# A transformer kernel's attentions: separate PSUM banks for scores, turned probabilities and outputs in place of one ring of seven

**Profiler page.** The page is one execution under the profiler, slowest core; times in us unless marked ns, Lnnn a source line. Parts: engine busy times, 40 slices in busy tenths (PEclk is TensorE's granted clock), DMA queues, the critical chain, the costliest instruction groups (busy, mean ns, idle before and its releaser), DMA issues. The chain is left out here.

```text
span 3502.7 us, 45916 instructions
## 1 busy us (share of the span) xinstructions
PE 3187.5 (91%) x19092; PEld 2586.3 (74%) x19092; DVE 1855.9 (53%) x3108; ACT 1480.5 (42%) x2404; POOL 0.2 (0%) x4
## 2 busy tenths in 40 slices
PE   7899987699997998999998799999988999978899
PEld 5789976588995666777774367777746788855799
DVE  5648766355865655423357743343464434366655
ACT  5446555154655443313243533232464323253544
POOL 0000000000000000000000000000000000000000
PEclk9999989999998999999999899999999999989899
DMA  6565553256553213444431134444243233231365
GB/s 218 169 206 168 178 159 113 73 175 198 175 168 110 65 61 97 128 137 132 133 96 36 54 114 135 130 134 131 76 145 115 90 96 97 78 95 37 118 184 156
DMA packets 281727, 436.19 MB, mean 125 GB/s; under 512 B 14672, under 2 KB 125520, under 8 KB 281520
## 3 DMA queue, kind: packets, MB, share of 16 engines
q1 hardware_dynamic: 278912, 428.80, 39.6%
q10 hardware_dynamic: 2608, 4.46, 0.4%
HBM read 432.16 MB, written 1.05 MB: 124 GB/s over the span
## 5 line engine op out<-in xcount | busy, mean ns | idle before, releaser
L1736 DVE TENSOR_TENSOR wlo_t<-raw_t,whi_t 128x1024 fp32r<-128x1024 f32 (+2 forms) x640 | 753.0, 1187 | 1190.7 <-ACT whi_t L1086 1190.2
L1086 ACT ACTIVATE whi_t<-raw_t 128x1024 fp32r<-128x1024 f32 (+2 forms) x640 | 652.3, 1027 | 1235.8 <-PE bank L661 1170.9
L659 PE MATMUL bank<-xn_hi,whi_t 128*128 128x256 f32 (+1 forms) x2720 | 923.9, 340 | 85.4 <-DVE wlo_t L1736 29.8
L661 PE MATMUL bank<-xn_hi,wlo_t 128*128 128x256 f32 (+1 forms) x2720 | 904.8, 333 | 0.0
L660 PE MATMUL bank<-xn_lo,whi_t 128*128 128x256 f32 (+1 forms) x2720 | 904.7, 333 | 0.0
L659 PEld LDWEIGHTS bank<-xn_hi,whi_t 128*128 128x128 f32 x2720 | 524.7, 193 | 174.7 <-issue 61.9
L660 PEld LDWEIGHTS bank<-xn_lo,whi_t 128*128 128x128 f32 x2720 | 525.3, 193 | 48.5 <-issue 2.2
L661 PEld LDWEIGHTS bank<-xn_hi,wlo_t 128*128 128x128 f32 x2720 | 524.3, 193 | 49.2
L659 PE MATMUL bank<-mlp_hi,whi_t 128*128 128x512 f32 (+1 forms) x1024 | 375.4, 367 | 0.0
L661 PE MATMUL bank<-mlp_hi,wlo_t 128*128 128x512 f32 (+1 forms) x1024 | 371.5, 363 | 0.0
L660 PE MATMUL bank<-mlp_lo,whi_t 128*128 128x512 f32 (+1 forms) x1024 | 371.4, 363 | 0.0
(11 more groups left out here) (407 smaller groups left out, 4181.6 us busy)
## 6 DMA issues: line engine op xcount, KB each, us to landing
bg_t<-in_w_mod SPq DMA_DIRECT2D x192, 512.0 KB, 3.8
raw_t<-in_w_mlp_in SPq DMA_DIRECT2D x128, 512.0 KB, 3.7
raw_t<-in_w_mlp_out SPq DMA_DIRECT2D x128, 512.0 KB, 4.2
raw_t<-in_ffn_w_up SPq DMA_DIRECT2D x80, 512.0 KB, 4.4
raw_t<-in_gla_w_in SPq DMA_DIRECT2D x48, 512.0 KB, 3.8
raw_t<-in_ffn_w_down SPq DMA_DIRECT2D x44, 512.0 KB, 4.7
raw_t<-in_xattn_wkv SPq DMA_DIRECT2D x32, 512.0 KB, 4.5
raw_t<-in_od_w_in SPq DMA_DIRECT2D x24, 512.0 KB, 3.9
```

Source lines behind the costliest of these rows:

```text
L659: nc.tensor.matmul(out, hi[:, kk - k0, col], x_hi, start=start, stop=False)
L661: ins = nc.tensor.matmul(out, lo[:, kk - k0, col], x_hi, start=False, stop=stop)
L1086: nc.scalar.activation(k.pair[s % NPAIR][0][:, 0:size], k.raw[s % NRAW][:, 0:size], ACT.Copy).then_inc(*k.w_hi.up(s))
L1736: nc.vector.tensor_tensor(lo, k.raw[s % NRAW][:, 0:size], hi.bitcast(F32), ALU.subtract).then_inc(*k.w_lo.up(s))
```

**Timings so far.**

| what | before |
|---|---|
| time, median of 3 | 3500.36 us (3499.62 to 3500.65) |
| profiled execution | 3504.32 us |
| its span in the profile | 3502.7 us |
| TensorE (PE) busy | 3187.5 us, 91% |
| VectorE (DVE) busy | 1855.9 us, 53% |
| ScalarE (ACT) busy | 1480.5 us, 42% |
| mean granted TensorE clock | 0.959 of full speed |

**Task.**

```python
# stack 1, layer 0: causal attention, 8 heads of 64, over 256 tokens (one block)
s = einsum('bhqd,bhkd->bhqk', q, k) * Dh ** -0.5;  s = where(tk <= tq, s, -inf)
out = einsum('bhqk,bhkd->bhqd', softmax(s), v)

# stack 1, both layers: attention to 256 memory rows, 4 heads of 256
s = einsum('bshd,bmhd->bhsm', q, k) * XATTN_HEAD_DIM ** -0.5
o = einsum('bhsm,bmhd->bshd', softmax(s, axis=-1), v)

# stack 2, layer 2 of 4: grouped attention, 16 query heads and 4 key heads of 64;
# context queries see the 256 context keys, latent queries all 512 keys
y_ctx = merge(sdpa(qc, kc, vc));  y_lat = merge(sdpa(ql, k_all, v_all))

# stack 2, every layer: modulation from a vector c, independent of all tokens
mod = silu(c) @ w_mod[i] + b_mod[i]        # 1024 x 6144 for each of 4 layers
```

**Patch.** The score, turn and output banks of an attention are now named: `take` hands out the next of the given banks, in a rotation of their own. Calls of `take` without a list, `turn_mod` among them, still go round all seven, with a counter of their own. The numbers of matmuls, copies and transfers stay as they were.

```diff
 FIVE_BANKS, TWO_BANKS = (0, 1, 2, 3, 4), (5, 6)
+SCORE_BANKS, TURN_BANKS, OUT_BANKS = (0, 1, 2, 3), (4, 5), (6,)
...
                 u = units[i]
-                banks = [take(("scores", tag, i, h)) for h in range(len(u.heads))]
+                banks = [take(("scores", tag, i, h), SCORE_BANKS) for h in range(len(u.heads))]
...
                 u = units[j]
-                banks = [take(("turn", tag, j, h)) for h in range(len(u.heads))]
+                banks = [take(("turn", tag, j, h), TURN_BANKS) for h in range(len(u.heads))]
...
                 u = units[j]
-                bank = take(("out", tag, j))
+                bank = take(("out", tag, j), OUT_BANKS)
```

**Forecast.** ScalarE and VectorE were taken to set the grouped attention's step, with TensorE ahead. Modulation takes add 12 us there and 6 us elsewhere, less 3 for removed waits and 3 for coinciding stalls: 12 us slower, 3512 us, range 3500 to 3527.

**After the run.** Run time went up by 0.83%.

| what | before | after |
|---|---|---|
| time, median of 6 | 3500.99 us | 3531.28 us (3530.28 to 3537.96) |
| ratio, 95% interval | | 1.0083 (1.0072 to 1.0094) |
| profiled execution | 3504.32 us | 3530.28 us |
| its span | 3502.7 us | 3528.6 us |
| mean granted TensorE clock | 0.959 | 0.956 |

The account below looks back on a forecast made before the run.

Parts of the forecast that it names:

- 17 takes of the modulation in the grouped attention: Grouped attention: the modulation's turn takes whichever of all seven banks is next and stalls; some 17 takes give 12 us.
- some 15 in the other three: Causal and two memory attentions: some 15 takes by the modulation, at 0.3 to 0.5 us each, 6 us.
- waits that go away: In the four attentions: banks that come free earlier remove 3 us of waits; at most about 5 us could go.
- stalls that fall together: Over the modulation's takes in the attentions: some stalls coincide, so 3 us come off the summed cost.
- who sets the step: Grouped attention: ScalarE and VectorE pass work to and fro, setting a step of about 3.6 us; TensorE keeps ahead.
- the mechanism, and its three forms: Modulation's takes: output bank costs 1.5 us, turning bank about 1, a bank of the next scores 0.5 to 1.
- the price of a take: Grouped attention, output bank taken at 2573.45: its last reader ends 2.7 us later, so about 1.5 us is lost.
- nothing for the own banks: Four attentions: the sum gave the split banks no added waits, only 3 us of waits removed.
- the second term: Own banks in the attentions: counted only as a gain, 3 us of waits removed.

**Why the loss was forecast and its size was not.**

**The main cause.** The kernel lost 30 us (3500.99 to 3531.28 us) mainly because the modulation's turn, a small piece of foreign work in the attentions, no longer got the oldest PSUM bank. In one ring of seven every take, the modulation's too, gets the bank whose results are oldest. With banks of their own for scores, turning and outputs, the modulation alone still counted round all seven and met banks just filled. TensorE waited 15.9 us for them in the grouped attention, where it had waited for none before. Handing the modulation the oldest score bank instead, with all else of the change in place, brought the kernel to 1.0017 of before (3509.89 against 3503.76 us). Always handing it the output bank made the loss 67 us (3570.41 against 3503.76 us). And keeping the old ring while the modulation takes banks out of turn cost 23 us (3526.36 against 3503.76 us) with no bank set apart at all. The wait for the bank's last reader cannot be left out, since the new result would fall on what is still to be read. The Trainium skill, "PSUM — Partial Sum Buffer", section "PSUM bank collisions raise a hardware error", has TensorE writing and VectorE or ScalarE reading one bank, in the same partitions, at once as an error; no run here shows that, since every take waits.

The smaller cause is the banks set apart themselves. With the modulation on the oldest score bank they still cost something, and the two parts compare like this (us over the kernel before; the medians are each against the kernel before of the same comparison):

| | four attentions | rest of the span | profiled span | median time |
|---|---|---|---|---|
| the change | 30.3 | -4.4 | 25.9 | 30.3 |
| own banks, modulation on the oldest score bank | 12.6 | -4.6 | 8.0 | 6.1 |
| difference, the modulation's takes | 17.7 | 0.2 | 17.9 | 24.2 |

That 30.3 stands twice in the first line is chance: the profiles differ by 25.9 us.

The forecast was: 17 takes of the modulation in the grouped attention, 12 us; some 15 in the other three, 6 us; less 3 us for waits that go away, less 3 us for stalls that fall together; 12 us in all, with a range that ended at 27 us. The direction and the mechanism were right, the size was not.

**Right: who sets the step.** The prediction read that ScalarE and VectorE pass the work to and fro in the grouped attention, that TensorE keeps ahead, and that earlier free banks could win at most 5 us. ScalarE's wait for maxima grew by 20.1 us (46.2 to 66.3), nearly the 20.7 us that the stretch grew: the loss came in where TensorE fell behind these two.

**Right: the mechanism, and its three forms.** The costs of the single takes can be read from how far each put off the exponentials of the next unit, against the kernel before:

| bank that the modulation took | takes | us in all | us each | forecast |
|---|---|---|---|---|
| scores just written | 5 | 2.1 | 0.4 | 0 |
| the pair that the next scores want | 4 | 4.3 | 1.1 | 0.8 |
| turning bank | 4 | 6.6 | 1.7 | 1 |
| output bank | 2 | 5.3 | 2.7 | 1.5 |

By the forecast's prices these fifteen takes come to 10.2 us; they cost 18.3 us, and six of the steps right behind one lost another 0.3 us each. In this reading nearly all of the 20.7 us hang on the takes; by the difference in the table above it is 13.8 us (20.7 less 6.9). The two causes do not simply add up, since both act through the same idle times of TensorE.

**Wrong: the price of a take.** It was worked out on one step, whose next scores are of 256 keys, at full clock, and used for all. There TensorE's scores ended 1.3 us before VectorE began their maxima. Where the next scores are of 512 keys they ended only 0.6 us before:

```profile
2582.21 1.13 PE L700 MATMUL bank<-gk,gq 64*128 64x512 f32 x4 [0.63 <-ACT gprobs L1190]
...
2583.97 1.28 DVE L1847 TENSOR_REDUCE small_t<-bank 128x1 f32<-128x512 f32 x2
```

Split by the scores that follow, the eight takes before 256 keys cost 5.6 us, against 5.1 by the forecast's prices; the seven before 512 keys cost 12.8 us, against 5.1 too. In four of those seven the granted clock also fell to its lower level. In one TensorE had worked at full clock, stood idle for 2.10 us, and then took 2.04 us for the scores instead of 1.13, and 1.08 us for the modulation's matmuls instead of 0.64: these two alone are 1.35 us of a delay of 3.13 us. Over the four takes the matmuls from the turn to the end of the scores took some 4.3 us longer than at full clock (an estimate from their durations), half of the 8.1 us by which the price was too low; the shorter lead and the takes priced at nothing are the rest. Of the two takes of the output bank, the one before 256 keys, with an idle time of 2.28 us, kept the full clock and cost 1.6 us, as forecast; the other, before 512 keys, with 2.59 us, was followed by half clock and cost 3.7 us. The mean granted clock over the grouped attention was 1.00 before, 0.94 after, and 0.89 with every take on the output bank. The Trainium skill, "TensorE: Matmul & The Clock Gate", section "Part 1: The HAM clock gate (the "warmup" mystery)", says that the clock gate follows how busy TensorE has been, and lists two states, 1.2 and 2.4 GHz; by that rule, the trace agrees: matmuls of one form at two speeds, slower after idle time.

**Wrong: nothing for the own banks, and 3 us off.** The forecast took 3 us off for waits that the change removes and had no term for waits that the fixed banks add. The waits removed were TensorE's while it was ahead (9.2 us and 3.8 us for ScalarE's exponentials) and won nothing. What the banks add is 12.6 us in the four attentions, and 6 us in the median time, by the kernel with the modulation on the oldest score bank. Two turning banks, taken in strict rotation, tie each turn to ScalarE's copy of the unit just before, where the ring tied it to an exponential that ends earlier. With the turning banks set apart and scores, outputs and modulation sharing a ring of the other five, the grouped attention took 127.9 us against 123.2, with 13.7 us of TensorE's waits for those copies against 1.4 before. The clock has a part in this too: 3.8 of the 4.2 us by which the exponentials fell behind there came in or right behind four short stretches (7 to 8.5 us each) whose granted clock was 0.76 to 0.80; outside them it was 1.00. The one output bank costs elsewhere: set apart alone it made the grouped attention 0.6 us longer (123.8 us), but each attention to the memory 1.3 us, where the turning banks cost 0.1 us at most. The causal attention grew by 3.2 us with the output bank alone and by 2.5 us with the turning banks alone; both together cost 3.1 us.

**Wrong: 3 us off for stalls that fall together.** Each exponential starts from the last, and in none of the 32 units of the grouped attention was any of the delay made up.

Put together: the takes cost 18 us by the profiled spans and 24 us by the medians, where the forecast had 15 (18 less 3), and the own banks 8 or 6 us, where it had taken 3 off. The sign of the second term is the step that failed most clearly; the price of a take before 512 keys is the other.

**Not foreseen, in the other direction.** The change shifts which bank every later take gets, outside the attentions too. In the kernel before, the product ahead of the grouped attention took a bank that still held the modulation's turned rows, and TensorE waited for VectorE to sum them:

```profile
2457.00 0.80 PE L659 MATMUL bank<-xn_hi,whi_t 128*128 128x512 f32 x1 [3.97 <-DVE mod_t L1751]
```

After the change that product got other banks and the wait is gone; the kernel's lag behind the kernel before fell from 13.4 us to 5.9 us in that stretch. Of the 13.4 us, 9.6 had come in the three smaller attentions and 3.8 elsewhere; behind the grouped attention the lag fell by another 0.8 us, to 25.9 us at the end. The old ring with the modulation out of turn shows the same more strongly: its attentions lost 33.1 us and its profiled span 22.4. This is read from one profile of each kernel and was not tested.

**What to carry to other kernels.**

When buffers are taken from a ring, everything that takes from it is part of its order: before splitting the ring, list every taker, and give each a pool in which its next buffer is the one longest free. Price a stall on the step where the engine's lead is shortest, not on one that happens to be at hand. Where the granted clock falls behind a stall, the work that follows costs more too (1.13 us of scores took 2.04 here), so give a sum with it at the lower level as well. And two buffers in strict rotation are fewer than seven shared ones, even if seven were never needed at once: check for each the reader that it now waits for. Do it in every kind of stretch: the same split cost by its output bank in one attention and by its turning banks in another.

**What the runs showed of the hardware.**

TensorE's granted clock can fall behind a single idle time of 2.1 us in work that is otherwise dense. In the 6.4 us before that wait TensorE was busy throughout, at a granted clock of 1.00 (2.4 GHz; the last 16 records, outputs, took 1.09 us, as in undisturbed steps). Behind the wait of 2.10 us the clock was at 1.2 GHz (0.51 in the mean from 2594.6 to 2598.1 us), and the scores of 512 keys took 2.04 us instead of 1.13. Behind a wait of 2.28 us for the output bank in the same run it stayed at 2.4 GHz:

```profile
2605.81 0.41 PE L618 MATMUL bank<-con_t,modrow 128*128 128x128 f32 x2 [2.28 <-DVE go_lo L1867]
...
2606.15 0.64 PE L603 MATMUL bank<-bg_t,silu_c 128*32 128x256 f32 x8
```

So the length of the last idle time alone does not tell whether the clock falls. With sixteen such waits, of 2.2 us on average (35.6 us in all), the granted clock of a stretch of 166.7 us was 0.89 in the mean.
